# The last four rows of two projections on four column groups of TensorE, their partial sums added by VectorE

## The edit

The four-row tile of the output projection and of each down projection is no longer one chain that accumulates in rows 0 to 3 of a bank. Its input blocks of 128 go to four column groups of the array (columns 0, 32, 64, 96), each of which writes rows of its own in the bank (0 to 3, 32 to 35, 64 to 67, 96 to 99). In a down projection each group has one matmul, in the output projection two that accumulate. VectorE then adds the four partial sums to x one after another, each waiting for the one before.

```diff
@@ output projection, TensorE
-                gemm(ps[0:rows, b, :], [(mixT[:, k, tok], wo[hf][:, k, :]) for k in range(8)]).then_inc(*pe_gemm("o", t, hf))
+                if t < 16:
+                    gemm(ps[0:rows, b, :], [(mixT[:, k, tok], wo[hf][:, k, :]) for k in range(8)]).then_inc(*pe_gemm("o", t, hf))
+                    continue
+                for k in range(8):
+                    q = 32 * (k % 4)
+                    ins = T.matmul(ps[q:q + 4, b, :], lhsT=mixT[:, k, tok], rhs=wo[hf][:, k, :], start=(k < 4), stop=(k >= 4),
+                                   tile_position=(0, q), skip_group_check=True)
+                ins.then_inc(*pe_gemm("o", t, hf))
@@ pe_down, TensorE
+        if t == 16:
+            for k in range(4):
+                ins = T.matmul(ps[32 * k:32 * k + 4, b, :], lhsT=rT[j % 2][:, k, tok], rhs=v[:, k, 512 * hf:512 * (hf + 1)],
+                               start=True, stop=True, tile_position=(0, 32 * k))
+            ins.then_inc(*pe_dn("dn", j, t, hf))
+            return
@@ output projection, VectorE
+                if t == 16:
+                    for k in range(4):
+                        if k:
+                            dve.wait_ge(*at("opart", hf, k - 1))
+                        V.tensor_tensor(out=x1[t][0:rows, 512 * hf:512 * (hf + 1)], in0=ps[32 * k:32 * k + 4, 2 * (t % 3) + hf, :],
+                                        in1=(x1[t] if k else src)[0:rows, 512 * hf:512 * (hf + 1)], op=ALU.add).then_inc(
+                            *(dve_dn("oadd", t, hf) if k == 3 else dve_dn("opart", hf, k)))
+                    continue
@@ add_down, VectorE
+                if t == 16:
+                    for k in range(4):
+                        if k:
+                            dve.wait_ge(*at("dpart", j, hf, k - 1))
+                        V.tensor_tensor(out=xv, in0=ps[32 * k:32 * k + 4, bank_of["dn", j, t, hf], :], in1=xv, op=ALU.add).then_inc(
+                            *(dve_dn("dadd", j, t, hf) if k == 3 else dve_dn("dpart", j, hf, k)))
+                    continue
```

## The program it belongs to

```python
    x = x + mixed.astype(x.dtype) @ w_o          # output projection, 1024 -> 1024
    # --- squared-ReLU MLP ---
    u = rms_norm(x, ln2) @ w_u                   # up, 1024 -> 4096
    x = x + jnp.square(jax.nn.relu(u)) @ w_d     # down, 4096 -> 1024
    # --- per-layer input embedding ---
    x = x + jax.nn.sigmoid(x @ w_pg) * (ple.astype(x.dtype) @ w_pl)
y = rms_norm(x, lnf_g)
```

## Where the time went without the edit

| | |
|---|---|
| time, median of 3 runs | 1568.17 us (1564.68 to 1570.65) |
| profiled execution | 1570.41 us, span of its slowest core 1569.4 us |
| spans of the 8 cores | 1552.0 to 1569.4 us |
| TensorE (PE) busy | 1440.7 us, 92% of the span |
| weight loads (PEld) | 772.7 us, 49% |
| VectorE (DVE) busy | 832.5 us, 53% |
| ScalarE (ACT) busy | 581.9 us, 37% |
| chain that ended last, by engine | PE 79%, DMA 5%, DVE 5%, issue 4%, ACT 3% |

### Profiler output for the unedited kernel

How to read it: one execution, slowest core, us unless ns; L and a number is a source line. 1 busy time by engine, 2 the same in 40 slices (tenths; PEclk the granted TensorE clock), 3 DMA queues, 4 the chain that set the end, 5 groups by cost and what they waited for, 6 DMA issues and landing times.

```text
span 1569.4 us, 26415 instructions; the slowest of 8 cores (1552.0 to 1569.4 us)
## 1 busy us (share of the span) xinstructions
PE 1440.7 (92%) x8887; PEld 772.7 (49%) x8887; DVE 832.5 (53%) x1549; ACT 581.9 (37%) x1273; POOL 283.2 (18%) x348
## 2 busy tenths in 40 slices
PE   5999988989559997998999997999999999999997
PEld 2445554556345543444555554554554554554443
DVE  2134436777544463554434444646556556656776
ACT  4554335555204544666222223530220220120664
POOL 2112204233261343444000001200000000000111
PEclk9999998999759998999999998999999999999999
DMA  9442242331382225111722015468999999971122
GB/s 222 119 102 88 91 92 53 66 67 39 80 135 77 64 62 104 31 31 29 175 41 55 1 29 147 97 119 134 152 175 157 176 161 153 167 138 53 55 81 81
DMA packets 60186, 152.91 MB, mean 97 GB/s; under 512 B 14164, under 2 KB 35801, under 8 KB 54936
## 3 DMA queue, kind: packets, MB, share of 16 engines
q0 software_dynamic: 8352, 43.52, 19.2%
q10 hardware_dynamic: 1540, 44.00, 14.4%
q1 hardware_dynamic: 50164, 63.71, 14.1%
HBM read 173.70 MB, written 65.01 MB: 152 GB/s over the span
## 4 chain that ended last, share of the span: by engine, by line
PE 79%; DMA 5%; DVE 5%; issue 4%; ACT 3%; SPq 2%; POOL 1%; DVEq 0%; ACTq 0%; POOLq 0%
PE psum L288 71%; DMA xt<-x 1%; PE psum L683 1%; SPq L1911 1%; DMA xr<-x 1%; DVE smq L1424 1%; DMA wscr<-ml 1%; ACT x2T L1267 1%; DVE sc L1354 1%; DMA lscr<-stT 1%; PE psum L631 1%; PE psum L652 1%; PE psum L810 1%; DMA ml<-lscr 1%; PE psum L717 1%
## 5 line engine op out<-in xcount | busy, mean ns | idle before, releaser
L288 PE MATMUL psum<-wm,rT 128*128 128x512 bf16 (+1 forms) x1088 | 240.7, 380 | 0.1
L288 PE MATMUL psum<-h2T,wm 128*128 128x411 bf16 (+1 forms) x1280 | 224.3, 337 | 1.1 <-ACT h2T L1223 1.1
L1603 DVE TENSOR_TENSOR xb<-psum,xb 128x512 f32<-128x512 f32 (+1 forms) x272 | 185.7, 689 | 44.9 <-DVE xb L1603 27.9
L1246 ACT ACTIVATE rl<-psum 128x411 f32<-128x411 f32 (+1 forms) x160 | 82.0, 513 | 317.5 <-PE psum L288 317.4
L288 PE MATMUL psum<-wr,hT 128*128 128x512 bf16 x768 | 187.1, 391 | 0.7 <-DVE rt L1669 0.7
L288 PEld LDWEIGHTS psum<-h2T,wm 128*128 128x128 bf16 x1280 | 123.9, 97 | 101.0 <-issue 3.7
L288 PEld LDWEIGHTS psum<-wm,rT 128*128 128x128 bf16 (+1 forms) x1088 | 104.6, 97 | 127.4 <-issue 5.5
L1612 DVE TENSOR_TENSOR rT<-psum,rl 128x411 bf16<-128x411 f32 (+1 forms) x160 | 93.7, 586 | 132.4 <-ACT rl L1246 132.4
L288 PE MATMUL psum<-hT,wqk 128*128 128x512 bf16 x640 | 154.2, 386 | 2.6 <-ACT q0T L1076 2.6
L288 PE MATMUL psum<-hT,t1w 128*128 128x411 bf16 (+1 forms) x640 | 119.2, 340 | 0.0
L288 PEld LDWEIGHTS psum<-wr,hT 128*128 128x128 bf16 x768 | 72.7, 101 | 80.4 <-issue 10.1
(11 more groups left out here) (212 smaller groups left out, 1942.1 us busy)
## 6 DMA issues: line engine op xcount, KB each, us to landing
ks<-ck ACTq DMA_DIRECT2D x16, 1023.5 KB, 39.1
vs<-cv ACTq DMA_DIRECT2D x16, 1023.5 KB, 32.4
wm<-w_up POOLq DMA_DIRECT2D x8, 1024.0 KB, 41.8
wm<-w_dn POOLq DMA_DIRECT2D x8, 1024.0 KB, 30.1
y<-xb SPq DMA_DIRECT2D x16, 512.0 KB, 2.7
kt<-rk SPq DMA_DIRECT2D x17, 432.0 KB, 3.4
xr<-x SPq DMA_DIRECT2D x14, 512.0 KB, 3.9
wr<-w_ret POOLq DMA_DIRECT2D x6, 1024.0 KB, 18.2
```

Source lines behind the costliest of these rows:

```text
L288: ins = T.matmul(out, lhsT=l, rhs=r, start=(i == 0), stop=(i == n - 1))
L1246: A.activation(out=rl[nu % 4][:, 0:w], in_=ps[:, nu % 4, 0:w], func=AF.Relu).then_inc(*act_up("rl", j, fi, bi))
L1603: V.tensor_tensor(out=xv, in0=ps[0:rows, bank_of["dn", j, t, hf], :], in1=xv, op=ALU.add).then_inc(*dve_dn("dadd", j, t, hf))
```

## Measured

New time over old: 1.0111, so slower.

| | before | after |
|---|---|---|
| time, median | 1567.24 us (4 runs) | 1586.07 us (4 runs) |
| ratio of after to before | | 1.0111, 95% interval 1.008 to 1.0141 |
| spans of the 8 cores, profiled execution | 1552.0 to 1569.4 us | 1566.1 to 1585.2 us |
| TensorE busy, slowest core | 1440.7 us | 1442.1 us |
| VectorE busy, slowest core | 832.5 us | 867.4 us |

The ratios, here and in the experiments, leave out disturbed runs that the medians count. The kernel is slower by 1.1%: 0.0111 of 1567.24 is 17.4 us, with an interval of 12.5 to 22.1 us.

What follows compares the result with a forecast made beforehand. TensorE was taken to set the pace where the change acts, with VectorE's slack some 2.7 us. Losses of 5, 6, 5, 4 and 2 us were given as about +21 us on 1568.2: 1589 us, range 1577 to 1601.

Steps and rivals of the forecast that it cites:

- The saving on TensorE: Four-row tiles: overlapping matmuls save 1.3 us per down projection, some 2.6 us once in the output projection, at most 13 us.
- The price of an add: Four-row tiles on VectorE: 0.68 us per add, 0.78 us when waiting for the previous; 4.7 us more per tile.
- The six boundaries: Down projection to next up projection: 5 us lost to waiting in all, plus 6 us for half pace.
- 0.8 us of waiting: Each down-to-up boundary: the late first squaring turns the saved 1.3 us into waiting and loses about 0.8 us.
- half pace: Behind about 2.1 us idle at boundaries, matmuls slow, losing up to 2 us each; half counted, 6 us.
- Ahead of the last down projection: Before the last down projection: nothing hides the extra adds, 5 us lost.
- The tail: End of the kernel: the extra adds delay the last tiles, 4 us lost.
- After the output projection: Behind the output projection: the normalised rows come late, 2 us lost.

## Afterwards

### Why the prediction was right

**The main cause.** Each of the nine four-row tiles replaced two adds on VectorE by eight, each waiting for the one before. Where a down projection ends they took VectorE 6.12 us, the two before 1.5, so 4.6 us more, while the column groups save TensorE 1.3 us. With the four adds per half tile but the old matmuls the cores took 579.6 us from the first four-row matmul of the output projection to the end, with the full change 580.0, before 564.4 (medians of eight cores): by these stretches the adds alone make the whole loss. (The whole time with the adds alone, 1584.41 us, was only 10.2 us over the kernel before; where the other 5 us went, wasn't shown.) With the column groups but only one add per half tile the kernel ran 10.2 us faster than before (ratio 0.9935; 553.9 us in that stretch); with the adds behind them, this saving turns into waiting. The result, 1586.07 us against a forecast of 1589, ratio 1.0111, is VectorE's serial work where TensorE or the end waits for it.

**The saving on TensorE was sized right.** The forecast was that eight matmuls of four rows shrink from 1.74 us by 1.3 us. They held TensorE 1.82 us before (1265.74 to 1267.56) and 0.53 us after, 1.29 us less; with the extra adds left out, each of the six places where a down projection is followed by an up projection really gave 1.28 us. Once in the output projection 2.6 us were forecast: its sixteen four-row matmuls took 1.03 us, 3.62 before, but with the extra adds left out only 1.7 us of that came through. The Trainium skill, TensorEngine Tiling (Array Packing), Key Properties, states that a change of tiling mode drains TensorE. The change adds no time of that kind here: the gaps in the weight loads ahead of and behind the four-row matmuls are 0.42 and 0.43 us after and were 0.42 and 0.44 us before. Whether the kernel before changes mode at these matmuls too, no run shows. Its lines, with the second of its two adds of the tile:

```profile
1265.74 1.38 PEld L288 LDWEIGHTS psum<-wm,rT 128*4 128x4 bf16 x8 [0.42 <-issue]
...
1267.56 7.43 PEld L288 LDWEIGHTS psum<-h2T,wm 128*128 128x128 bf16 x44 [0.44 <-issue]
...
1267.81 0.68 DVE L1603 TENSOR_TENSOR xb<-psum,xb 4x512 f32<-4x512 f32 x1 [0.18 <-PE psum L288]
```

**The price of an add was sized right.** An add of 4 rows costs what one of 128 rows costs, 0.68 us against 0.69 (the forecast's rows show the first alone), and one that waits for the add before it starts 0.78 us behind it, as forecast (6.12 us for eight). Two adds that don't wait for each other start 0.61 us apart in the kernel before, so the waiting is 0.17 us of the 0.78; whether adds arranged without it would hide better wasn't run. The same page of the Trainium skill, PSUM Bottleneck, warns that tiling speeds up TensorE but not the emptying of PSUM; here the number of reads of a four-row tile out of PSUM even went up fourfold.

**The six boundaries were mis-sized.** At each end of a down projection that an up projection follows, the forecast booked 0.8 us of waiting and about 1 us of half pace, 11 us together. Measured were 1.55 us together, 0.25 us each. Two terms were off. The first is the waiting. The forecast let the eight adds begin 0.66 us before the old start of the up projection. In fact the up projection starts 1.29 us earlier and the adds 0.25 us behind it, so 1.04 us before the old start, 0.4 us sooner than assumed; and the eight took 6.12 us, not 6.3. So the first squaring ended earlier, and the first matmul that needs its bank waited 1.5 us (1.37 us of it counted as idle), not 2.1, little more than the 1.29 us that TensorE had saved. The second is the clock, which did not fall: the granted clock was 1.00 in the 5.7 us behind that wait. With the change in the down projections of the first six parts alone the kernel took 1572.98 us, ratio 1.0002.

**Ahead of the last down projection it held.** The forecast was 5 us with nothing to hide the adds. The stretch from the last up matmul to the final stage grew from 33.95 to 38.90 us, with TensorE idle 3.37 and 2.06 us for VectorE.

**The tail was under-sized.** The forecast was 4 us; the two stretches of the final stage grew by 3.80 and 2.60 us. What the forecast left out was the clock there: behind two waits (2.42 and 1.73 us) the last tile's first eight gate matmuls ran at a granted clock of 0.50 and took 3.57 us, 1.89 us before. And the stage started at 0.50 on the core that ended last. Before, the stretch between the transposes took 109.5 us on four cores and 111.2 us on the four others, and of the two cores whose clock was read the longer one had started the stage near half clock (0.56) and the shorter one at 1.00. The lines of the kernel before, the last of them of the shorter core (the third number from the end of the last two is the granted clock):

```profile
1556.72 1.89 PE L288 MATMUL psum<-wm,x2T 128*4 128x512 bf16 x8 [1.29 <-ACT x2T L1267]
...
1444.06:1447.90 3.84, 3.84 (x16) 1.96 (x17) 0.69 (x1) 1.01 (x1) 0.00 (x0) 0.56 0.00 0
...
1430.20:1434.00 3.80, 3.80 (x24) 1.99 (x25) 1.39 (x2) 1.53 (x2) 0.00 (x0) 1.00 0.00 0
```

The pace of the matmuls says the same of the other cores: on the four at 111.2 us the first eight behind the transpose took 3.1 to 3.4 us, on two of the four at 109.5 us 1.89 (the other two have records missing). After, all eight cores took 113.7 to 114.5 us, and no core with a full record ran these eight under 3.2 us.

**After the output projection it was about right.** The forecast was 2 us. The first up stretch grew by 4.35 us, of which 1.7 us are its earlier start: from the first four-row matmul of the output projection to the first down projection TensorE takes 64.4 us, 61.7 before, 2.7 us more. Before the next full run of up matmuls TensorE idled 1.14, 1.80 and 0.60 us, where it had idled 1.05 us, and the granted clock of the 4.1 us behind that was 0.59. Two lines of before, then three of after:

```profile
1004.07 3.62 PE L288 MATMUL psum<-wo,mixT 128*4 128x512 bf16 x16
...
1015.61 2.59 PE L288 MATMUL psum<-h2T,wm 128*128 128x408 bf16 x14 [1.05 <-ACT h2T L1223]
...
1005.20 1.03 PE L984 MATMUL psum<-wo,mixT 128*4 128x512 bf16 x16
...
1016.80 0.33 PE L967 MATMUL psum<-identb,h2r 4*128 4x4 bf16 x8 [1.80 <-DVE h2r L1594]
...
1017.74 18.55 PE L288 MATMUL psum<-h2T,wm 128*128 128x408 bf16 x96 [0.60 <-DVE rT L1640]
```

**How near the total came is partly luck.** Loss of clock was counted at the six boundaries, where it didn't come (6 us, and 3.4 us too much waiting beside it), and not in the tail, where it did (2.4 us too little there in all). The forecast's terms add up to 22 us, though it gave 21; by stretches they came to 16 us, by the ratio to 17.4. The direction and the cause were forecast, and the places where nothing hides the adds; the total came within 3 us because errors of both signs partly cancelled.

### What to carry to other kernels

Price a split of the contraction by what the splitting adds to the engine that empties PSUM: here 1.3 us saved on TensorE bought 4.6 us on VectorE, because an add costs the same for 4 rows as for 128. Then ask at each place what runs meanwhile: behind six of nine tiles four free banks hid the adds and the change cost 0.25 us each, and at the three others it cost some 3 to 6 us each. Read such an effect by stretches between fixed instructions; most agree between cores within a few tenths, or fall on two values, where the totals of the cores differ by 17 to 19 us.

### What the runs showed that was not expected

Four matmuls of 128 by 4 weights and 512 columns with different inputs, on four column groups, overlap nearly fully: eight of them occupy TensorE for 0.53 us against 1.82 us in one chain.

The granted clock did not follow the length of a wait alone. It stayed at 1.00 behind 1.37 us of idle time at the boundaries, and after the first of two waits, 3.37 us, four matmuls still ran in 1.02 us; behind the second, 2.06 us, it was 0.50. In the kernel before, the start of the final stage ran at 0.56 on one core and at 1.00 on another of the same execution, with the same instructions in front of it. What decides between them, no run shows.
